# One program for three stages of a decoder trunk, and the causal mask added on TensorE

**Profile.** One profiled execution on the slowest core, in us unless ns is written; L12 is line 12 of the kernel. 1 busy time (PEld: TensorE's weight loads), 2 busy tenths in 40 slices (PEclk: granted clock), 3 DMA queues, 4 the chain that ended last, 5 costly groups with the idle time before them and its releaser, 6 DMA issues. The chain is left out here.

```text
span 1688.1 us, 26710 instructions; the slowest of 8 cores (1667.7 to 1688.1 us)
## 1 busy us (share of the span) xinstructions
PE 1422.0 (84%) x6984; PEld 641.6 (38%) x6984; DVE 882.6 (52%) x1297; ACT 830.0 (49%) x1186; POOL 425.4 (25%) x569
## 2 busy tenths in 40 slices
PE   3577787888777878869999984999999999999983
PEld 1133333333333333324444432444444444444431
DVE  4757665644776643124555552255555555555553
ACT  3154666778546578934444531243344334433432
POOL 2103231302232212211111111233333333333331
PEclk9677999999888999978889985999999999999996
DMA  9532121110220106059341102312232313231121
GB/s 202 98 83 54 57 54 54 54 54 20 85 55 13 41 10 108 20 98 180 86 118 39 39 26 73 118 45 81 86 103 69 115 54 103 71 113 54 54 55 64
DMA packets 44286, 122.69 MB, mean 73 GB/s; under 512 B 7263, under 2 KB 19824, under 8 KB 41072
## 3 DMA queue, kind: packets, MB, share of 16 engines
q1 hardware_dynamic: 27360, 96.89, 19.4%
q0 software_dynamic: 16784, 24.10, 8.9%
HBM read 102.98 MB, written 33.69 MB: 81 GB/s over the span
## 5 line engine op out<-in xcount | busy, mean ns | idle before, releaser
L593 ACT ACTIVATE pT<-ps 128x1024 bf16<-128x1024 f32 (+1 forms) x320 | 277.9, 892 | 160.8 <-PE ps L381 125.3
L397 PE MATMUL ps<-pT,V 128*128 128x512 bf16 (+3 forms) x640 | 186.6, 368 | 55.0 <-ACT dn L582 21.1
L381 PE MATMUL ps<-qT,kT 96*128 96x512 bf16 (+3 forms) x640 | 181.8, 366 | 41.0 <-ACT pT L593 30.7
L293 PE MATMUL ps<-hT,wreg 128*128 128x512 bf16 (+1 forms) x640 | 167.2, 401 | 21.5 <-DVE hT L645 12.4
L828 PE MATMUL ps<-hTG,wreg 128*128 128x512 bf16 x512 | 134.7, 415 | 1.2 <-DVE qt L1030 1.2
L1398 ACT ACTIVATE sa<-ps 128x512 bf16<-128x512 f32 x128 | 75.9, 593 | 121.0 <-PE ps L1217 71.4
L1217 PE MATMUL ps<-hu,wP 128*128 128x512 bf16 x512 | 122.6, 383 | 10.8 <-PEq L791 10.8
L1268 PE MATMUL ps<-wpg,x1nT 128*128 128x512 bf16 x512 | 119.1, 387 | 9.2 <-ACT x1nT L1418 9.2
L1470 DVE TENSOR_TENSOR t<-ps,sa 128x512 bf16<-128x512 f32 x128 | 85.5, 685 | 72.7 <-PE ps L1222 54.6
L1217 PE MATMUL ps<-wreg,wP 128*128 128x512 bf16 x512 | 121.0, 379 | 0.0
L381 PEld LDWEIGHTS ps<-qT,kT 96*128 96x128 bf16 x640 | 64.4, 101 | 136.6 <-issue 97.7
(11 more groups left out here) (171 smaller groups left out, 2467.5 us busy)
## 6 DMA issues: line engine op xcount, KB each, us to landing
xtP<-x SPq DMA_DIRECT2D x32, 512.0 KB, 4.9
out<-xtP SPq DMA_DIRECT2D x32, 512.0 KB, 3.0
xt<-x SPq DMA_DIRECT2D x16, 512.0 KB, 3.8
hTG<-x SPq DMA_DIRECT2D x16, 512.0 KB, 5.0
hu<-hT SPq DMA_DIRECT2D x8, 1024.0 KB, 4.9
hTG<-hu SPq DMA_DIRECT2D x8, 1024.0 KB, 9.6
hu<-hu SPq DMA_DIRECT2D x4, 2048.0 KB, 12.4
wreg<-hu SPq DMA_DIRECT2D x4, 2048.0 KB, 12.8
```

Of the source, the lines that this page charges most:

```text
L293: ins = pe.matmul(ps[o][0:width, :], lhsT=w[:, k, col:col + width], rhs=hT[:, k, :], start=k == 0, stop=k == 7)
L381: ins = pe.matmul(ps[o][:, c0:512], lhsT=kT[0:96, 2 * i + hh, T * 128:(T + 1) * 128], rhs=qT[b % 2][0:96, 2 * i + hh, c0:512], start=True, ...
L397: ins = pe.matmul(ps[4 + hh][:, c0:512], lhsT=V[:, T, i, hh:hh + 2, :].rearrange("p a d -> p (a d)"), rhs=pT[f % 3][:, hh, c0:512], start= ...
L593: act.activation(out=pT[f % 3][:, :, c0:512], in_=big[:, score_bank(f):score_bank(f) + 2, c0:512], func=AF.Exp, scale=SCALE).then_inc(*pro ...
```

**Starting point.**

| | us |
|---|---|
| median of 3 runs | 1675.42 |
| lowest, highest | 1674.55, 1807.38 |
| profiled execution | 1689.62 |
| its span, core 2 (slowest) | 1688.1 |
| span of core 4 (slowest of the other die) | 1674.0 |
| TensorE busy, share of the span | 1422.0, 84% |
| VectorE | 882.6, 52% |
| ScalarE | 830.0, 49% |
| GpSimd | 425.4, 25% |

**Computes.**

```python
def reference(x, p, positions, ...):          # x (16, 2048, 1024), one layer
    h = rmsnorm(x, norm_in_g)
    (cq, ckv, kr, gate_mla, gq, gk, gv, gk_low, gate_gla,
     merge_a, merge_b) = split_in(h @ w_in)
    q = rmsnorm(cq) @ w_uq                    # 8 heads of 64 + 32 (rotary)
    kv = rmsnorm(ckv) @ w_ukv                 # 8 heads of 64 keys, 64 values
    o_mla = mla_attention(...)                # block by block, see below
    y_a = (o_mla * silu(gate_mla)) @ w_mla_br
    log_a = log_sigmoid(gk_low @ w_gk_up + b_gk) / 16
    o_gla = rmsnorm(gla_chunked(gq, gk, gv, log_a))
    y_b = (o_gla * silu(gate_gla)) @ w_gla_br
    merged = sigmoid(merge_a) * y_a + sigmoid(merge_b) * y_b
    x = x + merged @ w_out
    e = rmsnorm(p @ w_ple)
    x = x + sigmoid(rmsnorm(x) @ w_ple_gate) * e
    return rmsnorm(x)

def mla_attention(...):                       # for each block of queries
    sc = (q_nope . k_nope + q_rope . k_rope) * 96 ** -0.5
    sc = where(kpos <= qpos, sc, -inf)
    return softmax(sc) @ v
```

**Modification.** Two things are one each, and the rest follows from them.

The mask becomes an addition ahead of the exponential: in a diagonal step each of the two score matmuls is followed by a matmul of the identity with `never`, a 128 x 128 matrix of 0 and -1e9, into the same 128 columns. VectorE's `mask` is gone, and `outputs` waits for the exponential alone. The matrix is made once, over constants that are no longer read. Scores use both pairs of banks in every block, the preparation two banks from block 1 on. The cost of N in `SHARE` goes from 16 to 9, which changes where TensorE puts each piece.

The three stages are built first, and one block then runs each engine through its three programs one after the other. Each engine waits at a seam for what `last` names: semaphores at their final values. The buffer `sg` moves in SBUF, and the clearing of G's state goes from the start of G to its second unit.

```diff
@@ helpers @@
-    def drain_pass(eng, name):
-        for n in sorted(signals):
-            v = 0 if known is None else known[1][name].get(n, 0)
-            if v:
-                eng.wait_ge(signals[n].sem, v)
+    def last(eng, *names):
+        for n in names:
+            eng.wait_ge(signals[n].sem, 1 if known is None else known[1][n])
+    def drain(eng, stage):
+        last(eng, *(n for n in sorted(signals) if n.startswith(stage + "_") and signals[n].total))
@@ constants @@
+        never = cst[:, 0:64].bitcast(BF16)
...
+                dve.wait_ge(*const_ready.at("ident"))
+                dve.tensor_scalar(out=never, in0=cst[:, C_TRI:C_TRI + 128], scalar1=-1.0, scalar2=1e9,
+                                  op0=ALU.add, op1=ALU.mult).then_inc(*const_ready.mark("never"))
@@ pass_M @@
-            SHARE = {"T": 1.0, "L": 5.0, "K": 5.0, "S": 9.0, "G": 5.0, "Q": 9.0, "R": 24.0, "X": 10.0, "N": 16.0, "V": 4.0}
+            SHARE = {"T": 1.0, "L": 5.0, "K": 5.0, "S": 9.0, "G": 5.0, "Q": 9.0, "R": 24.0, "X": 10.0, "N": 9.0, "V": 4.0}
...
-                    return 0 if one_set(flat[f][0]) else 2 * (f % 2)
+                    return 2 * (f % 2)
...
-                    return (6, 2, 7, 3) if one_set(b - 1) else (6, 7)
+                    return (6, 7)
@@ scores, outputs @@
-                                                start=True, stop=True)
+                                            start=True, stop=j < 4 * (b % 4))
+                            if j >= 4 * (b % 4):
+                                ins = pe.matmul(ps[o][:, c0:c0 + 128], lhsT=ident[:], rhs=never, start=False, stop=True)
...
-                            pe.wait_ge(*(masked.at(f) if j >= 4 * (b % 4) else prob.at(f)))
+                        pe.wait_ge(*prob.at(f))
@@ VectorE in pass_M @@
-                        def mask(f):
-                            b, i, j = flat[f]
-                            if j >= 4 * (b % 4):
-                                c0 = col0(b, j)
-                                dve.wait_ge(*prob.at(f))
-                                dve.tensor_tensor(out=pT[f % 3][:, :, c0:c0 + 128], in0=pT[f % 3][:, :, c0:c0 + 128], in1=tri[:, 0:2, :],
-                                                  op=ALU.mult).then_inc(*masked.mark(f))
@@ the first seam @@
+        PREPARED = ("M_pv", "M_h_out", "M_g_out", "M_k_rope", "M_q_rope", "M_proj_cp")
+        STORED = ("M_u_out0", "M_u_out1", "M_u_out2")
+        G_WEIGHTS = ("G_in_wP", "G_in_wml", "G_in_wgl_", "G_in_wo", "G_in_wpl", "G_in_wpg")
...
+                    last(pe, "M_prob", "M_h0_in", "M_g0_in", "M_in_wG0", "M_in_wG1", "M_in_wG2")
...
+                            if n == 0:
+                                last(pe, "M_den_ln", "M_o_cp")
...
+                    last(sp, *PREPARED)
+                    last(pool, *PREPARED, *STORED)
+                    last(act, *PREPARED, *STORED)
+                    last(dve, *PREPARED, *STORED)
...
+                                last(dve, "M_u_out3", "M_den_rc")
@@ the second seam @@
+                    last(pe, "G_ub_done", "G_hu0_in", *G_WEIGHTS)
+                    last(sp, "G_ub_done", "G_u_out0", "G_u_out1")
+                    last(pool, "G_ub_done", "G_u_out0", "G_u_out1")
+                    last(act, "G_ub_done", "G_u_out0", "G_u_out1")
+                    last(dve, "G_ub_done", "G_u_out0", "G_u_out1")
@@ one block @@
+        with nc.Block() as block:
+            @block.tensor
+            def _(pe):
+                for stage in (mla, gla, out_):
+                    stage[0](pe)
...
```

More of the change, by code:

```diff
@@ L68, in _program @@
     signals = {}
-    ends = {}
     def signal(name):
@@ L401, in _ @@
-                        for _ in prepare(0, []):
-                            pass
-                        for b in range(8):
-                            fill = prepare(b + 1, budgets(b)) if b + 1 < 8 else iter(())
-                            for i, j in steps(b):
-                                f = at_step[b, i, j]
-                                scores(f)
-                                if f >= 2:
-                                    outputs(f - 2)
-                                next(fill, None)
@@ new lines, in tensor @@
+                    for _ in prepare(0, []):
+                        pass
+                    for b in range(8):
+                        fill = prepare(b + 1, budgets(b)) if b + 1 < 8 else iter(())
+                        for i, j in steps(b):
+                            f = at_step[b, i, j]
+                            scores(f)
+                            if f >= 2:
+                                outputs(f - 2)
+                            next(fill, None)
+                    outputs(len(flat) - 2)
```

2069 lines of the change are left out of this document (1028 added, 1041 removed).

**Outcome.** New time over old: 0.9716, so faster.

The changed kernel took **1627.85 us** (median of 4 runs; the kernel before 1674.99 beside it), a ratio of **0.9716, 95% interval 0.9694 to 0.9738**: faster by 2.6 to 3.1%. The forecast was 1638.5 us in a range of 1619 to 1658, so the time lies inside, 10.7 us under the forecast. In some executions of nearly every kernel the cores of one die run at a lower clock and take longer; the ratios, and the times given for vector_old_banks_share9 and fill_more_waits, leave them out.

The account below looks back on a forecast made before the run. TensorE was taken to bound stages P and mostly G, no single engine most of M, with all idle at the seams. Seams 23.1 plus stage M 14.1 less 0.3 gave 36.9 us: 1638.5 us, range 1619 to 1658.

Parts of the forecast that it names:

- The seams: Idle gaps between stages M, G and P: closing them gains 13.3 us at the first and 9.8 at the second.
- constants: Before stage M: one small VectorE instruction more, costing 0.3 us.
- Masks off VectorE and onto TensorE: Stage M: gains 15.0 us in two 16-step blocks and 7.2 in longer ones; 256 mask matmuls cost 6.1.
- Score banks: The two 16-step blocks: preparation on two banks instead of four costs 2 us in all; no gain counted.
- Share of N at 0: K projections' share 16 to 9 in stage M: moves work between steps, adds none; 0, within 4 us.
- Last block stays at 68 us: Sign in stage M's last block: its length stays at 68 us, as ScalarE bounds it.
- A: The forecast case, chance 0.43: stage M gives 8 to 21 us, time 1631 to 1645 us.
- C: Chance 0.22: second score-bank pair gives 3.9 us twice, mask matmuls hide in waits; stage M gives 28.1, time 1624.5.
- B: Chance 0.24: only the seams gain; mask matmuls cost their full 16.9 us, stage M 4 us longer, time 1657.
- D: Chance 0.03: in 16-step blocks TensorE waits for VectorE to copy two preparation banks, others queue; 61 us, time 1714.
- E: Chance 0.03: seams stay, as a store holds the first TensorE instruction of G and P; time 1661.
- F: Chance 0.05: without the pause all cores run stage G at core 2's lower clock, costing 18 us; time 1656.

Follow-up runs that it names:

- vector_old_banks_share9: Changed kernel with the mask back on VectorE and the old score banks, N at 9 kept: 1639.2 and 1640.4 us, ratio 0.9801.
- fill_more_waits: Changed kernel plus unused TensorE matmuls in waits of the last block, beside the 16-step blocks and before first scores of blocks 1 and 5: 1620.2 and 1621.5 us.
- seams_mask: Kernel before with the seams closed and the mask moved to TensorE matmuls; old score banks, N at 16: 1633.38 us, ratio 0.9741.
- share6: Changed kernel with the share of N at 6 instead of 9: 1637.17 us, ratio 0.9769.
- seams_mask_banks: Changed kernel with N at 16 instead of 9, so seams, mask matmuls and new score banks: 1632.92 us, ratio 0.9731.

**Why the prediction was right or wrong.**

**The seams: right.** 13.3 forecast for the first, 14.2 measured on core 4 (13.9 to 14.3 over the kernels); it is the end without the table load, 13.9, and 0.3 us beyond it. The second is a term sized too large: 9.8 forecast, 8.5 on core 4 and 8.9 as the median. P's first matmul does not start with G's last copy, as the step had it, but 1.3 us behind it (0.9 on most cores), which no running work fills. P itself shortened by 1.9 us on core 4, which the sum had at nothing; the prediction had named a change of P's own length as a sign of being wrong, and why it did is open. That the two seams add up to the forecast within half a microsecond is luck: the first gave 0.9 us more, the second 1.3 less. Seams and constants alone: 22.8 forecast, 21 by the medians and 24 by the ratio.

**Masks off VectorE and onto TensorE: the net 16.1 measured 20, in other places.** The price on TensorE was near: 6.1 forecast, 7.5 and 6.9 on its two sides (3.0 and 8.0 by stage M's length). The trace's 0.066 us per matmul fits; that 0.36 of the work counts was taken from one block at two clocks, and the runs bear out its size, not its reason. The Trainium skill (TensorE: Matmul & The Clock Gate, "Back-to-back issue gap") has about 81 ns for such a matmul; the rows above show 0.06. The gain was missed twice. In the 16-step blocks 15.0 less their part of the price (64 of 256 matmuls, 1.5) should have come, and 6.6 did: the step took every wait of VectorE for its masks as the blocks' own, while others stood behind: in seams_mask the first 16-step block still has TensorE waiting 3.8 us for an exponential and 3.7 for a copy. In the longer blocks 2.6 net should have come, and 14.9 did. The step counted TensorE's 7.2 us of direct waits for the mask; it left out that the copies behind a mask come sooner, and it left out the clock, which in seams_mask was at its low level for 88 us of M against 106. The two misses, 7 us too much and 12 too little, partly cancel: that the term came within 4 us is luck, too.

**Score banks: forecast 2 us dearer, measured nothing** (0.9722 and 0.9716). With the mask on VectorE, the reason given for a cost, VectorE as the bound of these blocks, holds: there the new banks cost 6.6 and 4.5 us in the two blocks. With the mask on TensorE they cost 2.2 and 1.5 us with N at 16, near the forecast, and nothing with N at 9. The 3.9 us that they might have gained did not show either. The step weighed the banks against the kernel before and not against the kernel that the rest of the change makes.

**Share of N at 0: the step that failed.** It gave 5 to 7 us of the time with the mask on TensorE and 13 with it on VectorE. In all three the intervals of the ratios overlap; stage M's length in the traces, 5, 11 and 15.5 us shorter, carries them, and share6 shows with its intervals apart that the share moves the time. "It moves work between steps and adds none" is true of the work, not of the waits and not of the clock. A table load and a pair's end that meet in one step cost TensorE 5.2 us of waiting, the gate alone 4.1. And of the 10.8 us that stage M lost from seams_mask_banks to the changed kernel, 6.0 are busy time with the same matmuls, beside 16 us less at the low clock; 4.1 are idle time. The step bounded it at 4 us in each 16-step block and looked at no other; from seams_mask_banks to the changed kernel block 0 lost 3.4 us, blocks 1 and 2 lost 2.3 and 2.4, block 3 1.9, blocks 4 and 6 1.0 and 1.9, and blocks 5 and 7 gained about 1 each. The rows that could have told a part of it, ScalarE's long stretch at the gate and the step in which it stands, were in the trace of before and in the order of the change; the 3.4 us of block 0, the largest piece, were not traced to a wait.

**The sum.** Part by part the medians give 21 for the seams (22.8 with the constants forecast), 20.4 for the mask (16.1), 0.5 for the banks (-2) and 5.1 for the share (0). So the share missed by 5.1 us, the mask by 4.3, the banks by 2.5 and the seams by 1.8 the other way, each uncertain by some microseconds as the intervals are wide.

**Last block stays at 68 us: wrong in its reason.** From exponential to exponential it had 66.2 us and has 68.4 as the median, 66.7 where the clock stays at 1.00 and 70.2 where its mean is 0.93. ScalarE bounds it only while TensorE's clock is full.

**The rivals.** A had the right mechanism for the seams and about the right price, but the time lies under A's 1631 to 1645, as stage M gave more than its 8 to 21 us. It lies nearer to C (1624.5), but C's reason, score banks at 3.9 us twice, is refuted. B falls: the 16-step and the longer blocks both gained. D's chain was seen only with the mask on VectorE. E falls by the seam's rows. F falls: G took 273 us on all eight cores, at a mean clock of 0.95 in the row of core 4, and the 290 us of die 0 in the profile before did not return. The Trainium skill (TensorE: Matmul & The Clock Gate, "Seeing it yourself") would have TensorE budgeted at 1.95 GHz; no stage of the changed kernel shows so low a mean clock over its length (0.95 and 0.97 of 2.4 GHz in the rows of G and P, 0.94 in M by the table's low time).

Of the signs named beforehand, these came: idle before G under 1 us, the table load gone, the first 16-step block near 60 us (61.7), no wait of TensorE for an exponential over 2 us in the two 16-step blocks of core 4, no VectorE wait for an exponential to mask, copies waited for longer (up to 3.1 us for a query tile). These did not: the second 16-step block at 62 (65.3), the 64-step block at 102 or more (99.3), P's first matmul 1.4 us behind the one before (2.23), the last block unchanged.

**What stays open.** Why the pauses of the last block bring the clock down in one kernel and not in another: before has the same pauses and stays at 1.00 on all eight cores, and so do two of the eight cores of the changed kernel. The fills show that in this block there is no fall without the pause, not that the pause is enough. How the mask's 14.9 us in the long blocks divide between earlier copies and the clock was not separated. Nor was the share's gain, beyond the meetings at the gate: why another order leaves less time at the low clock is open.

**What to carry to other kernels.**

A gap between stages in which every engine is idle is the surest term of such a sum: 23.1 us were forecast for two of them and 22.7 came. Ahead of costing a moved instruction, list what each in-order engine does in the step that it moves to: two rare long pieces, here a gate with its table loads and the end of a pair, cost TensorE 1 to 2 us more in one step than apart (5.2 against 4.1, 4.5 against 2.6), and this can be read in the order and the trace of before. Where TensorE is waited for, count its pauses twice, once as idle time and once for the clock that may fall behind them; a few throwaway matmuls in a pause that is there anyway can be worth more than they take. A change made of parts should be costed in the order in which they are safe: here the second bank pair cost 11 us in two blocks with the mask on VectorE, 3.7 with it on TensorE, and nothing once the share was 9 as well.

**What the runs showed of the hardware.**

The granted clock of TensorE fell to half behind pauses of 0.55 and 1.05 us with two matmuls between them, at 13 of 32 such places in the changed kernel's last block and at none of 32 in the kernel before; each microsecond at the lower level cost 0.44 us of busy time in a block where TensorE was nearly always busy. Behind a pause filled with six matmuls of 0.22 us it stayed at full in all 72 cases. A mask matmul of 128 columns that accumulates onto a score bank stands 0.06 us behind its neighbour at full clock, and 256 of them cost about 7 us in all (3 to 8 by the different measures), under half of their own time.
